# Differential attention's product with the values: one fp32 product in place of two rounded halves

**Profile.** The page is one execution under the profiler, slowest core; times in us unless marked ns, Lnnn a source line. Parts: engine busy times, 40 slices in busy tenths (PEclk is TensorE's granted clock), DMA queues, the critical chain, the costliest instruction groups (busy, mean ns, idle before and its releaser), DMA issues.

```text
span 1192.5 us, 15754 instructions; the slowest of 8 cores (1182.4 to 1192.5 us)
## 1 busy us (share of the span) xinstructions
PE 1132.8 (95%) x6188; PEld 975.6 (82%) x6188; DVE 672.9 (56%) x980; ACT 425.3 (36%) x752; POOL 303.1 (25%) x207
## 2 busy tenths in 40 slices
PE   6889999999999999999999968989999999999996
PEld 5668888888888888888888746878999888889996
DVE  6766666666666666666666597666655443332202
ACT  6843333333333333333332355544544332220001
POOL 0132222222222222222222256512323321000001
PEclk9899999999999999999999999999999999999998
DMA  9311111221111111111122620321302110969840
GB/s 263 128 53 53 53 54 53 54 54 53 54 53 54 53 53 54 54 54 53 54 53 54 171 81 1 122 61 42 105 21 94 34 42 25 338 238 293 295 131 19
DMA packets 48393, 106.54 MB, mean 89 GB/s; under 512 B 5696, under 2 KB 18496, under 8 KB 48192
## 3 DMA queue, kind: packets, MB, share of 16 engines
q1 hardware_dynamic: 48320, 105.54, 28.6%
HBM read 103.39 MB, written 2.13 MB: 88 GB/s over the span
## 4 chain that ended last, share of the span: by engine, by line
PE 83%; DVE 8%; ACT 4%; DMA 3%; issue 2%; POOL 1%; SPq 0%; DVEq 0%; ACTq 0%
PE ps L847 18%; PE ps L848 17%; PE ps L849 17%; PE ps L1027 12%; PE ps L1187 7%; PE ps L1209 3%; PE ps L1055 2%; PE ps L1132 2%; DMA raw<-w_v 1%; PE ps L1167 1%; PE ps L998 1%; DVE x L1862 1%; PE ps L1134 1%; DVE resid L1856 1%; DVE sq L1845 1%
## 5 line engine op out<-in xcount | busy, mean ns | idle before, releaser
L847 PE MATMUL ps<-operands_a,op_hi 128*128 128x512 f32 x352 | 137.9, 392 | 11.4 <-DVE b L1820 11.4
L1791 DVE TENSOR_TENSOR op_lo<-op_sum,op_hi 128x512 fp32r<-128x512 f32 x118 | 90.8, 782 | 97.2 <-POOL op_sum L2389 96.0
L848 PE MATMUL ps<-operands_a,op_hi 128*128 128x512 f32 x352 | 137.4, 390 | 0.0
L849 PE MATMUL ps<-operands_a,op_lo 128*128 128x512 f32 x352 | 137.4, 390 | 0.0
L2395 POOL TENSOR_TENSOR hidden<-hidden,rstd 128x512 f32<-128x512 f32 x44 | 68.9, 1568 | 261.5 <-ACT hidden L1425 261.5
L847 PE MATMUL ps<-hidden_r,wdh 128*128 128x512 f32 x320 | 125.2, 391 | 3.2 <-DVE wdl L1826 3.2
L848 PE MATMUL ps<-hidden_r,wdh 128*128 128x512 f32 x320 | 125.2, 391 | 0.0
L849 PE MATMUL ps<-hidden_r,wdl 128*128 128x512 f32 x320 | 125.1, 391 | 0.0
L1923 DVE TENSOR_TENSOR y<-ps,y 128x1024 f32<-128x1024 f32 x72 | 87.7, 1219 | 53.8 <-PE ps L849 53.8
L1388 ACT ACTIVATE hidden<-ps 128x512 f32<-128x512 f32 x80 | 47.8, 598 | 162.4 <-PE ps L849 160.8
L1027 PE MATMUL ps<-x,wh 128*128 128x512 f32 (+1 forms) x320 | 97.3, 377 | 0.2 <-POOL wl L2419 0.2
(11 more groups left out here) (266 smaller groups left out, 2315.9 us busy)
## 6 DMA issues: line engine op xcount, KB each, us to landing
w<-wg SPq DMA_DIRECT2D x22, 512.0 KB, 5.7
w<-wu SPq DMA_DIRECT2D x22, 512.0 KB, 5.9
w<-wd SPq DMA_DIRECT2D x22, 512.0 KB, 5.0
wd_raw<-wd SPq DMA_DIRECT2D x80, 128.0 KB, 2.4
a_raw<-wg SPq DMA_DIRECT2D x22, 256.0 KB, 3.8
a_raw<-wu SPq DMA_DIRECT2D x22, 256.0 KB, 4.8
op_sum<-wg SPq DMA_DIRECT2D x20, 256.0 KB, 4.2
op_sum<-wu SPq DMA_DIRECT2D x20, 256.0 KB, 2.6
```

The lines of the kernel that those rows point to most:

```text
L847: pe.matmul(out, wa, xa, start=start, stop=False, skip_group_check=True)
L848: pe.matmul(out, wa, xb, start=False, stop=False, skip_group_check=True)
L849: return pe.matmul(out, wb, xa, start=False, stop=stop, skip_group_check=True)
L1791: dve.tensor_tensor(op_lo[:, op_slot(op), :, :], op_fp32(c, op), op_hi[:, op_slot(op), :, :].bitcast(F32), ALU.subtract).then_inc(op_ready, 1)
```

**Old kernel.**

| what | value |
|---|---|
| time, three runs | 1194.56, 1195.1, 1197.41 us; median 1195.1 |
| the profiled execution | 1194.32 us; span of its slowest core (core 1) 1192.5 us |
| spans of the eight cores | 1182.4 to 1192.5 us |
| granted TensorE clock, mean of a core | 0.982 to 0.992 of full speed |
| TensorE busy | 1132.8 us, 95% of the span |
| VectorE, ScalarE, GpSimd busy | 672.9, 425.3, 303.1 us |
| 920 to 940 us | TensorE busy 20.00 us, VectorE 7.04, ScalarE 6.66; clock 1.00 |
| 940 to 960 us | 18.89, 9.19, 7.37; clock 1.00 |
| 960 to 980 us | 18.22, 9.83, 4.99; clock 1.00 |
| 980 to 1000 us | 20.00, 6.37, 5.02; clock 1.00 |
| 1000 to 1020 us | 20.00, 10.22, 5.49; clock 1.00 |
| 1020 to 1040 us | 19.00, 6.09, 5.11; clock 1.00 |
| 1040 to 1060 us | 16.65, 9.08, 5.91; clock 0.91 |

**Task.**

```python
def diff_attention(q, k, v, q_pos, k_pos, lam):
    ...
    def attn_map(qc, kc):
        s = jnp.einsum('bqhd,bkhd->bhqk', qc, kc).astype(jnp.float32) * scale + bias
        return jax.nn.softmax(jnp.where(mask, s, -jnp.inf), axis=-1)

    w = attn_map(q1, k1) - lam * attn_map(q2, k2)
    return jnp.einsum('bhqk,bkhd->bqhd', w, v.astype(jnp.float32))

def token_mixer(hn, past, w_in, ...):
    p = hn @ w_in
    ...
    d_o = run_attention(lambda qb, pb: diff_attention(qb, d_k_all, d_v_all, pb, k_pos, lam), d_q, q_pos)
    d_o = rms_norm(d_o, subln_g) * (1.0 - lam_init)
    o = jnp.concatenate([sb_o.reshape(b, n, SB_WIDTH), d_o.reshape(b, n, DIFF_WIDTH)], axis=-1)
    return o.astype(hn.dtype) @ w_out, (sb_k, sb_v, d_k, d_v)
```

**Modification.** The values of the last two pairs of heads (the differential ones) are kept as one fp32 tile `v_diff`, in the place of the high part; ScalarE writes it and VectorE no longer writes a low part for them. The turned weights are kept as one fp32 tile `dw`, copied by ScalarE; VectorE's `turned_lo` and its twelve calls go. A block of keys takes one fp32 product of 132 columns, and the result is one half: `head_out` is one copy in place of a copy and an addition. The waits follow the new writers. Two things are not shown: the storing of the values' rows waits as `wait_pair` does, and `turned_hi` is called `turned_out` wherever it is called.

```diff
@@ -398,6 +398,7 @@
         where[0] = shared
         pair_at = [at(f"values{p}", [P, 2, NB, PAIR], F32R) for p in range(2)]
         vh, vl = [v[:, 0, :, :] for v in pair_at], [v[:, 1, :, :] for v in pair_at]
+        v_diff = [at(f"v_diff{p}", [P, NB, PAIR], F32, shared + 4 * 2 * NB * PAIR * p) for p in range(2)]
         kf = at("kf", [P, SLOTS], F32)
         kh, kl = at("kh", [P, SLOTS], F32R), at("kl", [P, SLOTS], F32R)
         qsum, qf = at("qsum", [P, MQ], F32), at("qf", [P, MQ], F32)
@@ -419,8 +420,7 @@
         where[0] = temps
         DTW = MQ * 3
         maps = at("maps", [P, 2, 3, SLOTS], F32)
-        dw = at("dw", [P, 2, 2, DTW], F32R)
-        dwh, dwl = dw[:, :, 0, :], dw[:, :, 1, :]
+        dw = at("dw", [P, 2, DTW], F32)
         diff_end = where[0]
         where[0] = max(diff_end, sb_end)
         assert where[0] <= 224 * 1024, where[0]
@@ -1093,7 +1096,10 @@
 
             def wait_pair(pair):
 
-                pe.wait_ge(v_lo, NVADD * (pair + 1))
+                if pair < 2:
+                    pe.wait_ge(v_lo, NVADD * (pair + 1))
+                else:
+                    pe.wait_ge(v_hi, NB * 2 + NVADD * (pair - 1))
 
 
 
@@ -1136,7 +1142,7 @@
                 last.then_inc(dt_full, 1)
 
             def diff_values(e, g):
-                pe.wait_ge(dwl_ready, 3 * e + g + 1)
+                pe.wait_ge(dw_ready, 3 * e + g + 1)
                 if g == 0:
                     wait_pair((SB_UNITS + e) // 2)
                     if e:
@@ -1145,16 +1151,9 @@
                         pe.wait_ge(o_done, SB_UNITS)
                 for b, kb in enumerate(GROUPS[g]):
                     vc, wc = slice((e % 2) * P, (e % 2 + 1) * P), slice(b * MQ, (b + 1) * MQ)
-                    last = both(O[:, 0:MQ2], vh[e // 2][:, kb, vc], vl[e // 2][:, kb, vc], dw[:, (3 * e + g) % 2, :, wc],
-                                start=g == 0 and b == 0, stop=kb == GROUPS[-1][-1])
+                    last = pe.matmul(O[:, 0:MQ], v_diff[e // 2][:, kb, vc], dw[:, (3 * e + g) % 2, wc],
+                                     start=g == 0 and b == 0, stop=kb == GROUPS[-1][-1])
                 last.then_inc(dav_done, 1)
-
-            def both(out, wa, wb, moving, start, stop):
-
-                pe.matmul(out, wa, moving, start=start, stop=False)
-                return pe.matmul(out, wb, moving, start=False, stop=stop)
-
-
 
             def late_ready(piece):
                 n = LATE_N[piece]
@@ -1544,7 +1543,7 @@
             tile_root(3, psC[:, 1, :], 1)
 
             def v_high(pair, t):
-                hi, _ = v_split(pair, t)
+                hi = v_split(pair, t)[0] if pair < 2 else v_diff[pair % 2][:, t, :]
                 if t >= VADD0:
                     wait_value(act, pair, t)
                     act.activation(hi, vadd[:, t - VADD0, :], ACT.Copy).then_inc(v_hi, 1)
@@ -1552,7 +1551,8 @@
                     if pair:
                         act.wait_ge(p_full, INDEX["V", pair, t] + 1)
                     scale = row_rstd[:, NB:NB + 1] if t == 0 and pair < 2 else row_rstd[:, t:t + 1]
-                    act.activation(hi, v_bank(pair, t), ACT.Copy, scale=scale).then_inc(v_hi, 1)
+                    act.activation(hi, v_bank(pair, t), ACT.Copy,
+                                   scale=scale).then_inc(v_hi if pair < 2 else free_sem(("V", pair, t)), 1)
 
             def q_high(unit):
                 act.wait_ge(q_raw, unit + 1)
@@ -1662,12 +1662,12 @@
                 act.activation(maps[rows, e % 2, r, :], maps[rows, e % 2, r, :], ACT.Exp, scale=SLOPES[e], bias=nm[rows, r:r + 1],
                                accum_out=ls[rows, r:r + 1]).then_inc(de_done, 1)
 
-            def turned_hi(e, g):
+            def turned_out(e, g):
                 w = MQ * len(GROUPS[g])
                 act.wait_ge(dt_full, 3 * e + g + 1)
                 if 3 * e + g >= 2:
                     act.wait_ge(dav_done, 3 * e + g - 1)
-                act.activation(dwh[:, (3 * e + g) % 2, 0:w], DT[:, 0:w], ACT.Copy).then_inc(dwh_ready, 1)
+                act.activation(dw[:, (3 * e + g) % 2, 0:w], DT[:, 0:w], ACT.Copy).then_inc(dw_ready, 1)
 
             def sub_norm(e):
 
@@ -2099,7 +2099,10 @@
 
                 for item in items:
                     if item[0] == "V":
-                        (value_raw if item[2] >= VADD0 else value_low)(*item[1:])
+                        if item[2] >= VADD0:
+                            value_raw(*item[1:])
+                        elif item[1] < 2:
+                            value_low(*item[1:])
 
             def evacuate_keys(items):
                 for item in items:
@@ -2116,7 +2119,7 @@
                         value_raw(*item[1:])
                 for item in items:
                     if item[0] == "V":
-                        if item[2] >= VADD0 or not values_out:
+                        if item[1] < 2 and (item[2] >= VADD0 or not values_out):
                             value_low(*item[1:])
                     elif item[0] == "Q":
                         query_low(item[1])
@@ -2256,12 +2259,6 @@
                     dve.tensor_scalar(D[:, m, :], ident, coef[:, m:m + 1], None, ALU.mult)
                 dve.tensor_scalar(D_tail[tail, :], tail_rows[tail, :], coef[tail, 2:3], None, ALU.mult).then_inc(d_ready, 1)
 
-            def turned_lo(e, g):
-                w = MQ * len(GROUPS[g])
-                dve.wait_ge(dwh_ready, 3 * e + g + 1)
-                dve.tensor_tensor(dwl[:, (3 * e + g) % 2, 0:w], DT[:, 0:w], dwh[:, (3 * e + g) % 2, 0:w].bitcast(F32),
-                                  ALU.subtract).then_inc(dwl_ready, 1)
-
             def sub_scale(e):
                 dve.wait_ge(sub_root, e + 1)
                 d = SB_UNITS + e
@@ -2277,39 +2274,28 @@
 
                 dve.wait_ge(dav_done, 3 * e + 3)
                 head = att[:, SB_UNITS + e, :]
-                dve.tensor_copy(head, O[:, MQ:MQ2]).then_inc(do_half, 1)
-                dve.wait_ge(do_half, e + 1)
-                dve.tensor_tensor(head, O[:, 0:MQ], head, ALU.add).then_inc(do_done, 1)
+                dve.tensor_copy(head, O[:, 0:MQ]).then_inc(do_done, 1)
 
             for e in range(3):
...
             for g in range(3):
-                turned_lo(2, g)
                 biased(3, g)
             head_out(2)
             diagonals(3)
             sub_scale(1)
-            turned_lo(3, 0)
-            turned_lo(3, 1)
             sub_scale(2)
-            turned_lo(3, 2)
             head_out(3)
             sub_scale(3)
 
```

More of the change, by code:

```diff
@@ L478, in build_program @@
         p_free = [sem("p_free0"), sem("p_free1")]
-        q_half, do_half, hg_ready = (sem(n) for n in ("q_half", "do_half", "hg_ready"))
+        q_half, hg_ready = (sem(n) for n in ("q_half", "hg_ready"))
         z_full, zs_ready, u_ready, e_ready, l_ready, sp_ready, sph_ready, spl_ready = (
@@ L490, in build_program @@
                              "d_ready"))
-        dt_full, dwh_ready, dwl_ready, dav_done, do_done = (
-            sem(n) for n in ("dt_full", "dwh_ready", "dwl_ready", "dav_done", "do_done"))
+        dt_full, dw_ready, dav_done, do_done = (
+            sem(n) for n in ("dt_full", "dw_ready", "dav_done", "do_done"))
         sub_sq, sub_root, sub_scaled = (
@@ L742, in values_out @@
                 if pair + 1 < UNITS // 2:
-                    sp.wait_ge(v_lo, NVADD * (pair + 1))
+                    if pair < 2:
+                        sp.wait_ge(v_lo, NVADD * (pair + 1))
+                    else:
+                        sp.wait_ge(v_hi, NB * 2 + NVADD * (pair - 1))
                     sp.wait_ge(v_stored, 16 * (pair + 1))
@@ L1127, in turn @@
                 if e or g:
-                    pe.wait_ge(dwl_ready, 3 * e + g)
+                    pe.wait_ge(dw_ready, 3 * e + g)
                 for x, kb in enumerate(GROUPS[g]):
@@ L1300, in _ @@
             pe.wait_ge(do_done, HEADS_DIFF)
-            pe.wait_ge(dwl_ready, 3 * HEADS_DIFF)
+            pe.wait_ge(dw_ready, 3 * HEADS_DIFF)
             for d in OUT_ORDER[4:]:
@@ L1705, in _ @@
                 if e:
-                    turned_hi(e - 1, 0)
+                    turned_out(e - 1, 0)
                 exps(e, 2)
@@ L1711, in _ @@
                 if e:
-                    turned_hi(e - 1, 1)
+                    turned_out(e - 1, 1)
                 evacuate(FILL_DIFF[e][2])
@@ L1717, in _ @@
                 if e:
-                    turned_hi(e - 1, 2)
+                    turned_out(e - 1, 2)
                 evacuate(FILL_DIFF[e][3])
@@ L1723, in _ @@
                     split_hi(("Q", 7))
-            turned_hi(2, 0)
-            turned_hi(2, 1)
+            turned_out(2, 0)
+            turned_out(2, 1)
             exps(3, 0)
-            turned_hi(2, 2)
+            turned_out(2, 2)
             exps(3, 1)
@@ L1731, in _ @@
             sub_norm(1)
-            turned_hi(3, 0)
-            turned_hi(3, 1)
+            turned_out(3, 0)
+            turned_out(3, 1)
             sub_norm(2)
-            turned_hi(3, 2)
```

(6 more changed lines are left out.)

**Outcome.** The edit hardly moved the run time (-0.49%).

| | before | after |
|---|---|---|
| time, median of nine executions | 1197.41 us | 1192.15 us |
| ratio after / before | | 0.9951, 95% interval 0.9931 to 0.9970 |
| the profiled execution | 1194.32 us | 1194.05 us |
| spans of its eight cores | 1182.4 to 1192.5 us | 1178.6 to 1192.3 us |
| VectorE busy, slowest core | 672.9 us | 657.7 us |

Some executions, of either kernel, ran with one die slowed down; the ratio leaves them out, the medians don't.

A forecast was written before the change was run, and what follows sets the result against it. TensorE was taken to bound the differential heads' attention, at full clock until about 1040 us; 0.6 + 1.3 + 0.6 + 0.3 = 2.8 us would take 1195.1 to 1192.3 us, range 1190.3 to 1195.2.

The forecast's parts named there:

- 32 blocks of cheaper products: Differential heads' attention on TensorE: a block of keys costs 0.22 us instead of 0.24, over 8 blocks and 4 heads 0.6 us.
- the wait for the turned weights: TensorE's 1.8 us wait for the turned weights' low half falls, as ScalarE's copy is enough; 1.3 us come back.
- the values' subtractions ahead of the second head's scores: TensorE's 1.1 us low-half wait, placed at the first head, shrinks by about the 0.48 us subtraction, perhaps more: 0.6 us.
- the end of the last head: The 0.4 us wait for the squares mostly goes, as a low half and the 0.30 us copy leave the chain: 0.3 us.
- The bound that kept the wait from giving back all its 1.8 us: Scores behind the turned-weights wait need the key's low half, ended by VectorE only at 976.3 us; 1.3 us come back.
- the wait of 1.0 us for the last head's diagonals: Last differential head: this wait was to stay, as its chain holds none of the removed work.
- within 0.3%: Whole kernel: time within 0.3% of before, chance 0.66.
- the class that was given 0.28: Whole kernel: faster by over 0.3%, chance 0.28.
- The way to slower: fp32 products showing weight loads cost 0.32 us a block, adding 2.5 us; if freed waits reappear too, about 1197.5 us.

**Why the prediction was right in its mechanism and too small in its gain.**

**The main cause.** The kernel got 0.5% faster (ratio 0.9951, 0.9931 to 0.9970, some 5.9 us), and by the runs chiefly because TensorE no longer waits 1.8 us for VectorE's low half of one group of turned weights, the first head's last; a wait of 0.9 us for the third head's key is left there. That wait cost twice: about 1.2 us directly, and on a part of the cores a stretch at half clock behind it. With VectorE's step put back at all twelve places the kernel took 1.000 (0.998 to 1.002) of the time before; the changed kernel's gain was gone. With it put back at that one place the differential heads took 1.2 us more at full clock, of the 1.4 us that all twelve places cost, and three of eight cores fell to half clock behind the wait, where none did after the change. That one place carries the time of all twelve is inferred from these two; its own time was not measured.

**Why that wait was 1.8 us long.** The step itself takes 0.43 us. It stood in VectorE's line behind two small operations that make the third head's diagonals, and these took 3.24 us beside two operations of GpSimd that work on SBUF, ending at 975.61 us where GpSimd's ended at 975.51; at the last head, with GpSimd idle, the same two take 0.48 us. By an estimate from these rows the low half would have been done 2.8 us sooner with the pair at 0.48 us, at about 974.3 us and before TensorE stopped for it at 975.3 us. So moving GpSimd's work away from that place might have removed the wait without any change of the products. No run tried it. The pair is still there after the change (3.31 us), just ahead of the key's low part, for which the 0.9 us that are left are waited.

**The sum at full clock, forecast 2.8 us, measured 3.0 us.** On cores without a fall of the clock the stretch from the first row operation of the differential heads to FF2 went from 126.7 to 123.7 us, and the stages beside it hardly changed (156.9 and 156.7 us ahead of it, 135.5 and 135.6 us behind it, on the quickest core). By parts:

| term | forecast | measured |
|---|---|---|
| 32 blocks of cheaper products | 0.6 us | 0.5 us, with two rounded products put back |
| the wait for the turned weights | 1.3 us | 1.2 us, with that one step put back |
| the values' subtractions ahead of the second head's scores | 0.6 us | 0.8 us, with them put back |
| the end of the last head | 0.3 us | not tried by itself; 0.5 us is what the three others leave of 3.0, and 0.2 of it came back with the eleven other steps |

The products' term was rounded up: ten records in 1.12 us make 0.224 us a block and not 0.22, and 32 blocks then give 0.5 us. The term of the values' subtractions was the furthest off, 0.6 for 0.8 us. The bound that kept the wait from giving back all its 1.8 us was right: the third head's scores wait for the key's low part next, and began 0.25 us after it ended. (The two times that the prediction set against each other, 977.8 and 976.3 us, are 1.5 us apart; it took 0.2 off without a word, and the 0.25 us are what it stands for.) And the wait of 1.0 us for the last head's diagonals stayed, as said.

**The step that failed.** The prediction took the wait for the turned weights at the price that it had on the slowest core, where the clock stayed full until about 1040 us: "so 1.3 us come back". It looked at no other core's clock, and put the half clock behind the wait at nothing. In the profiled execution of the kernel before, four of eight cores fell to 1.2 GHz within 2 us of the end of that wait, and lost 1.5 to 4.7 us more than the 126.7 us of the others; the mean over the eight cores fell from 128.2 to 123.7 us, 4.5 us and not 3.0. That the wait brings the fall was tried from both sides:

| kernel | wait there | cores of eight that fell behind it |
|---|---|---|
| before | 1.8 us | 4 |
| change with all twelve steps back | 1.9 us | 6 |
| before with seven products added one head later | 1.8 us | 7 |
| change with one step back | 1.9 us | 3 |
| change | 0.9 us, for the key's low part | 0 |
| change with two rounded products | 0.8 us, the same | 0 |
| change with the values' subtractions back | 0.9 us, the same | 0 |
| before with seven products in the wait | 0.2 us | 0 |

With the wait of 1.8 or 1.9 us, 20 of 32 cores fell; with at most 0.9 us, none of 32. The last row is the cleanest: there nothing was made shorter, TensorE was only kept busy. Each row is one execution of eight cores, and not all were taken on one chip; beside the last row, on its chip, stands the change with one step back, with 3 of 8. The length of a wait alone does not decide: behind the 1.0 us wait for the last head's diagonals, which every one of these kernels has, 10 of 64 cores fell, and none of 32 behind a 1.1 us wait before the second head's scores, which four of them have.

The Trainium skill, in "TensorE: Matmul & The Clock Gate", Part 1, says that activity releases the throttle, and names two states of the clock gate, half and full rate; the trace agrees, with score products of 0.43 us behind the wait and of 0.23 us elsewhere.

**What the clock is worth in the time stays partly open.** A fall at that place cost a core 1.5 to 3.1 us. The metric is the slowest of eight cores, and these also fall elsewhere, in FF1 and at its end, so that the core that fell here needn't be the slowest. In the profiled execution of before it wasn't, and both profiled executions took about 1194 us. The share of the clock in the 5.9 us is therefore put at what the 3.0 us leave, 0.6 to 5.3 us by the interval; that is a remainder and not a measurement. Two things are in keeping with it. With the twelve steps back, 1.6 us of the 3.0 at full clock were left and would make 0.9987, and the ratio was 1.000 (its interval begins at 0.998). With the values' subtractions put back no core fell there either, the stretch at full clock was 2.2 us below that of the kernel before, and the ratio of 0.9956 (0.9939 to 0.9973) is a gain of 5.3 us, 3.2 at the least. With the wait filled the ratio was 0.9997 (0.9943 to 1.0052), which decides nothing: two of its eight executions took 1207 us, as one of nine of the kernel before took 1208, and the medians of the others, 1192.7 and 1196.0 us, are a hint of some 3 us and no more. Nor is all of the mean the change's doing: two of the four cores fell once more at 1021 to 1028 us, some 2 us behind the 1.0 us wait for the last head's diagonals. With such falls on 10 of 64 cores, that none of eight had one after the change may be chance.

**The forecast as numbers.** It named 1192.3 us, 1190.3 to 1195.2, and 1192.15 us was measured. That they agree so closely is luck: the kernel before measured 1197.41 us in the same comparison, where the forecast started from 1195.1, and the gain was about twice the 2.8 us foretold. Measured as a gain it was too small, and what came lies outside the "within 0.3%" that was held the likeliest (0.66), in the class that was given 0.28.

**The way to slower** (an fp32 product between rounded ones costing 0.32 us a block) did not come: three blocks took 0.68 us, 0.23 us each.

**What to carry to other kernels.**

Where rounded halves are made only for one product with few columns, count the steps that the second half costs the other engines, and look for the one place where such a step stands last before TensorE: of twelve steps one carried 1.2 of their 1.4 us. Then look at what stands ahead of that step in its engine's line, which here took longer than the step itself (3.24 us and 0.43). Price a wait of TensorE on all cores, with the granted clock of the stretch behind it: here the same 1.8 us wait was followed by a fall that cost some cores 1.5 to 3.1 us more than others. Where such a wait can't be taken away, a few products into a free bank can keep the clock up: here seven of them left the stretch as long as it was on six of eight cores. What that is worth in the time is still to be measured.

**What the runs showed of the hardware.**

- TensorE fell to 1.2 GHz behind a wait of 1.8 or 1.9 us that came after a stretch of nearly unbroken work (20.00 us of 20 from 940 to 960 us on core 4 of the kernel before), on 20 of 32 cores, and not once in 32 where it was kept busy there or where the wait was 0.9 us at most. A short wait isn't safe everywhere: 10 of 64 cores fell some 2 us behind the 1.0 us wait at the last head.
- Two small operations of VectorE (128 x 128, with a scalar) took 3.24 us (before) and 3.31 us (after) together where GpSimd worked on SBUF, and 0.48 us at the last head, where it did not. The Trainium skill, in "SBUF — State Buffer", section "Who interferes with whom", says that VectorE in the modes with two ports, which such an operation can enter, and GpSimd share a pair of ports that only one of them holds at a time, the other being blocked fully; the trace agrees, as the pair ended at 977.26 us and GpSimd's second operation at 977.18 us after the change, and at 975.61 and 975.51 us before it. By these rows it made the 1.8 us wait long before the change, and sets when the third head's scores begin after it; no run moved GpSimd's work to try that.
- An fp32 product of 132 columns and two rounded ones of 264 columns each cost nearly the same on TensorE, 0.23 and 0.24 us.
